# Second-expert weight refills issued by ScalarE on its own DMA queue, in a hybrid encoder layer with a 32-expert MoE

## The chip, the cores and the metric

One core of one Trainium2 chip. The metric is the device time in microseconds (us) of one execution, all of it: from the first load to the last store. The kernel before takes 1111.97 us, the median of 3 runs (1109.78 to 1113.19).

## The reference, cut to what matters

One encoder layer for 256 tokens of 1024 channels, all in float32: a norm, a projection, two mixers (a gated linear recurrence run in both directions, and a convolution module), a projection back, and then a mixture of experts:

```python
n2 = rmsnorm(h) * norm2_w
logits = n2 @ router_w + router_b            # (256, 32)
top 4 of 32 experts per token, gates = softmax of their logits
hdn = x_e @ w1[e] + b1[e]                    # w1[e]: 1024 x 2048
act = min(hdn[:, :1024], 7) * sigmoid(1.702 * ...) * (clip(hdn[:, 1024:], -7, 7) + 1)
y_e = act @ w2[e] + b2[e]                    # w2[e]: 1024 x 1024
h  += sum over the chosen experts of gate * y_e
y   = rmsnorm(h) * final_norm_w
```

Every expert is visited, so that the weights of all 32 of them, 8 MB for w1 and 4 MB for w2 each, are read from HBM once.

## The kernel before

**Front.** For the first 180 us the kernel does the norm, the projections, the two mixers and the router. In that time SyncE (SP) loads the projection weights and, as their places come free, the first expert weights.

**Pairs and steps.** The experts are handled in 16 pairs (2n, 2n+1), each with a block of up to 64 tokens; the two blocks of a pair lie side by side in TensorE's columns. The work of a pair is 8 UP steps (w1) and 4 DOWN steps (w2). Each step multiplies 1 MB of weights of the first expert (k = 0) and 1 MB of the second (k = 1), in 16 matmuls of line L1421. The DOWN steps of pair n - 1 come after the UP steps of pair n. The semaphore `s_mm` counts finished steps, 192 in all. Between steps TensorE gathers the tokens of the next pair (L1363, L1379), transposes (L1440, L1450, L1391) and combines outputs (L1468).

**The ring.** Weights lie in a ring of 18 slots of 1 MB, used as 9 doubles. A unit j is a double: 2 MB of one expert, enough for two steps. Even j belong to first experts, odd j to second ones, and units 2s and 2s+1 feed steps 2s and 2s+1. Units 0 to 8 are loaded during the front. Each later unit j takes the place of unit j - 9 when the step that last reads it has finished:

```python
UNITS = [(n, kind, c // HALF, k) for n, kind, c in STEP if c % HALF == 0 for k in range(2)]
def released(j, side):
    return HALF * ((j - DOUBLES) // 2) + (HALF if side is None else side + 1)
IN_HALVES = set(range(DOUBLES, 4 * DOUBLES)) | set(range(len(UNITS) - 24, len(UNITS)))
```

So one count of `s_mm` releases one refill of a second expert and the next one of a first expert: units 9 and 10, then 11 and 12, and so on. The units of IN_HALVES (9 to 35 and 168 to 191) are moved as two 1 MB transfers (L365), each behind its own step; the others as one of 2 MB (L361). SP walks through all of them in the order of their release: it waits for `s_mm`, issues, and goes on. Its last refill, a half of unit 191, is cut in two (L370), and behind it comes the load of the final norm's weights (L374).

**ScalarE (ACT)** has no part in the refills. Ahead of its loop over pairs (L586) it runs, in program order, `x_copy_first(0)` to `(3)`, the copy of the transposed gates (L583), and `gates_copy(0, 0)` (L564). The last waits for `gates_to_rows(0)`, which TensorE runs after its third step. In the loop it copies gathered tokens (L557), gates (L564), the UP results (L531, L537), takes the sigmoid (L550), and copies the DOWN result (L543).

Of the kernel before, what the change touches and what calls it, by code (L numbers as in the profile page):

```python
# [45 lines left out]
CW = 512  # L46
# [5 lines left out]
PAIRS = E // 2  # L52
# [28 lines left out]
HALF = 2  # L81
# [41 lines left out]
def encoder_layer(nc, x, w_in, w_out, w1, w2, prm, dww, b1, b2, router_w, router_b,  # L123
# [17 lines left out]
    with keep:  # L141
# [146 lines left out]
        def unit_slot(j, side):  # L288

            return HALF * FIRST[j % DOUBLES] + side  # L290

        def done(n, kind, c):

            if isinstance(n, int):
                return STEP[n, kind, c] + 1
            return sum(STEPS) * n + C * kind + c + 1
# [12 lines left out]
        def small(k):  # L309

            return ps[:, (6, 7, 5)[k % 3], 0:T].rearrange("p (a j) -> p a j", j=SUB)

        block = keep.enter_context(nc.Block())


        @block.sync
        def _(sp):
            for t in range(NT):
                sp.dma_start(h[:, t, :], x_v[:, t, :]).then_inc(x_in[t], 16)
            sp.dma_start(ident, consts[:, K_ID:K_ID + P]).then_inc(c_in, 16)  # L320
            sp.dma_start(rows[0:TAPS * CH, 0, :], dww).then_inc(p_in, 16)
            sp.dma_start(rows[0:PRM, 1, :], prm).then_inc(p_in, 16)

            def load_front(pos, src):
                part = slice(4 * (pos % 2), 4 * (pos % 2) + 4)
                sp.dma_start(ring[:, pos % F_SLOTS].rearrange("p (c n) -> p c n", c=4), src[:, part, :])\
                  .then_inc(full[pos % F_SLOTS], 16)

            for i, col in enumerate(W_IN_COLUMNS):
                for pos in (2 * i, 2 * i + 1):  # L330
                    if pos >= F_SLOTS:
                        sp.wait_ge(proj, (pos - F_SLOTS) // 2 + 1)
                    load_front(pos, w_in_v[:, :, col * CW:(col + 1) * CW])
            for i in range(2):
                for pos in (2 * (N_IN + i), 2 * (N_IN + i) + 1):
                    sp.wait_ge(proj, (pos - F_SLOTS) // 2 + 1)
                    load_front(pos, w_out_v[:, :, i * CW:(i + 1) * CW])

            def weight(e, kind, c):

                view = (w1_v, w2_v)[kind]
                return view[e, c] if isinstance(e, int) else view[bass.ds(e, 1), c].rearrange("e p n -> p (e n)")

            for j, side in transfers()[:-1]:
                n, kind, c, k = UNITS[j]
                slot = unit_slot(j, side or 0)
                if j >= DOUBLES:
                    sp.wait_ge(s_mm, released(j, side))
                elif slot < 2 * N_IN - F_SLOTS:
                    sp.wait_ge(proj, N_IN)  # L350
                elif slot < 2 * N_FRONT - F_SLOTS:
                    sp.wait_ge(hprod, H * (3, 5)[slot // 2 - 1])
                elif slot < F_SLOTS:
                    sp.wait_ge(proj, slot // 2 + 1)
                elif slot < 16:
                    sp.wait_ge(prod, N_GROW + 2)
                else:
                    sp.wait_ge(lev, BASE + 1)
                    sp.wait_ge(oms_ps, 1)
                if side is None:  # L360
                    sp.dma_start(ring[:, slot:slot + HALF].rearrange("p s n -> p (s n)"), weight(2 * n + k, kind, c))\  # L361
                      .then_inc(full[slot], 16)
                else:
                    cols = slice(side * 4 * CW, (side + 1) * 4 * CW)
                    sp.dma_start(ring[:, slot], weight(2 * n + k, kind, c)[:, cols]).then_inc(full[slot], 16)  # L365
            j, side = transfers()[-1]
            sp.wait_ge(s_mm, released(j, side))
            for half in range(2):
                slot = unit_slot(j, side)
                sp.dma_start(rows_of(ring[:, slot], half),  # L370
                             rows_of(weight(2 * PAIRS - 1, DOWN, STEPS[DOWN] // HALF - 1)[:, 4 * CW:8 * CW], half))\
                  .then_inc((full[slot], late_in)[half], 16)
            sp.wait_ge(s_mm, released(len(UNITS), None))
            sp.dma_start(wrow, final_w.partition_broadcast(P)).then_inc(fw_in, 16)  # L374
            sp.wait_ge(tabled, 1)
            n_more = sp.value_load(nextra[0:1, 0:1], min_val=0, max_val=EXTRA)
            with sp.If(n_more > 0):
                with sp.Fori(0, XPAIRS) as i:
                    with sp.If(i * 2 < n_more):
                        es = [sp.value_load(table[0:1, 0, bass.ds(i * 2 + k, 1)], min_val=0, max_val=E - 1)  # L380
                              for k in range(2)]
                        for kind in (UP, DOWN):
                            for c in range(STEPS[kind] // HALF):
                                for k in range(2):
                                    xu = 2 * (C // HALF * kind + c) + k
                                    slot = HALF * X_RING[xu % X_DOUBLES]
                                    sp.wait_ge(s_mm, sum(STEPS) * (PAIRS + i) + max(HALF * ((xu - X_DOUBLES) // 2 + 1), 0))
                                    sp.dma_start(ring[:, slot:slot + HALF].rearrange("p s n -> p (s n)"),
                                                 weight(es[k], kind, c)).then_inc(full[slot], 16)
                    sp.nop()  # L390
            sp.wait_ge(y_ok, 1)
            sp.dma_start(out_v[:, 0, :], h[:, 0, :]).then_inc(y_out, 16)
            for half in range(2):
                sp.wait_ge(y_ok, 2 + half)
                cols = slice(half * CW, (half + 1) * CW)
                sp.dma_start(out_v[:, 1, cols], h[:, 1, cols]).then_inc(y_out, 16)
            sp.wait_ge(y_out, 48)
# [18 lines left out]
        def _(act):  # L416
# [108 lines left out]
            def evacuate_glu(n):  # L525
                act.wait_ge(s_mm, done(n, UP, C - 1))
                if isinstance(n, int) and n == 0:
                    act.wait_ge(tabled, 1)
                else:
                    act.wait_ge(s_tg, 2 * n)  # L530
                a.activation(hid[:, 0, :], pair(0), ACT.Copy).then_inc(s_evg, 1)  # L531
# [7 lines left out]
            def evacuate_out(n):  # L539
                act.wait_ge(s_mm, done(n, DOWN, STEPS[DOWN] - 1))  # L540
                if not (isinstance(n, int) and n == 0):
                    act.wait_ge(s_comb, PIECES * n)
                a.activation(y[:], pair(2), ACT.Copy).then_inc(s_evo, 1)  # L543

            def sigmoid(n, hf):
                act.wait_ge(s_glu, 2 * n + hf + 1)
                if not (isinstance(n, int) and n == 0):
                    act.wait_ge(s_act, 2 * (n - 1) + hf + 1)
                part = slice(4 * hf, 4 * hf + 4)
                a.activation(sig[:, part], glu[:, part], ACT.Sigmoid, scale=ALPHA).then_inc(s_sig, 1)  # L550

            def x_copy(n, buf, hf):
                act.wait_ge(s_xps, 2 * n + hf + 1)
                if isinstance(n, int) and n >= 2:
                    act.wait_ge(s_mm, done(n - 2, UP, C - 1))
                src = ps[:, 7, :].rearrange("p (c s) -> p c s", c=4)
                a.activation(xg[:, buf, 4 * hf:4 * hf + 4], src, ACT.Copy)\  # L557
                 .then_inc(s_x, 1)

            def gates_copy(n, buf):  # L560
                act.wait_ge(s_gps, n + 1)
                if isinstance(n, int) and n >= 3:
                    act.wait_ge(s_comb, PIECES * (n - 2))
                a.activation(gsel[:, buf], ps[:, 7, 0:NT * P].rearrange("p (i t) -> p i t", i=NT), ACT.Copy)\  # L564
                 .then_inc(s_gt, 1)
# [17 lines left out]
            a.activation(gT, ps[0:E, 4, 0:T], ACT.Copy).then_inc(gT_sb, 1)  # L583
            x_copy_first(3)
            gates_copy(0, 0)
            for n in range(PAIRS):  # L586
                if n + 1 < PAIRS:
                    for hf in (0, 1):
                        x_copy(n + 1, (n + 1) % 2, hf)
                    gates_copy(n + 1, (n + 1) % 3)  # L590
                evacuate_glu(n)
                evacuate_linear(n)
                for hf in (0, 1):
                    sigmoid(n, hf)
                if n > 0:
                    evacuate_out(n - 1)
            act.wait_ge(tabled, 1)
            n_more = act.value_load(nextra[0:1, 0:1], min_val=0, max_val=EXTRA)
            act.wait_ge(s_comb, PIECES * (PAIRS - 1))
# [1021 lines left out]
```

## Time and profile before

| | |
|---|---|
| median of 3 runs | 1111.97 us |
| the profiled execution, its own time | 1111.73 us |
| span from first to last instruction in it | 1109.8 us |
| TensorE matmuls busy | 1047.2 us (94% of the span) |
| VectorE, ScalarE busy | 315.6 us (28%), 138.1 us (12%) |
| moved by DMA | 426.95 MB, mean 385 GB/s |

The time of the execution and the span differ by 1.9 us, which lie outside the first and the last instruction. Busy shares are averages over stages with different limits: the front, the 16 pairs, and a short end. TensorE's busy time includes time in which its pipelined matmuls overlap, so that a high share does not say that it sets the pace. The DMA share of a stretch is the mean busy share of the core's 16 DMA engines; 1.00 or more means that no engine has a pause.

### The profile page before, as it was taken

Reading aid. Unit: us, or ns where it says so; the run is one execution under the profiler, and the core shown is the slowest. Engines: PE = TensorE matmul, PEld = TensorE weight load, DVE = VectorE, ACT = ScalarE, POOL = GpSimd, SP = SyncE. Lnnn points to the kernel's source line nnn. Section 1 sums busy time; section 2 is a strip of 40 time slices with the busy share of each in tenths; the row PEclk is TensorE's granted clock in tenths of the full one; section 3 lists DMA queues with packets and bytes.
Section 4 is the critical chain, followed back from the end, with each engine's and each line's share of the span. In section 5 each row is a group of like instructions: output and inputs, shape, how many; then the busy total and the mean of one; then the engine's idle time right before and its main releaser. Section 6 shows DMA issues by size and latency. Waiting matters only on the chain.

```text
span 1109.8 us, 13153 instructions
## 1 busy us (share of the span) xinstructions
PE 1047.2 (94%) x5578; PEld 470.8 (42%) x5578; DVE 315.6 (28%) x723; ACT 138.1 (12%) x212; POOL 2.8 (0%) x12
## 2 busy tenths in 40 slices
PE   8999999999999999989899999898998989989987
PEld 7885755443434343434343333333343424333332
DVE  1987563232222212122221212030202121221223
ACT  3012212101010101100101010101010101101012
POOL 1000000000000000000000000000000000000000
PEclk9999999999999999989999999999999999989999
DMA  9942366999999999999999999999999999999993
GB/s 343 355 152 106 154 250 262 415 418 420 421 427 428 428 427 427 429 426 427 429 425 429 428 428 428 428 427 427 428 428 428 426 428 430 423 422 421 421 420 149
DMA packets 47916, 426.95 MB, mean 385 GB/s; under 512 B 5604, under 2 KB 6032, under 8 KB 16880
## 3 DMA queue, kind: packets, MB, share of 16 engines
q1 hardware_dynamic: 46096, 424.32, 91.5%
q10 hardware_dynamic: 1760, 1.75, 0.5%
q8 instruction: 47, 0.77, 0.3%
q14 instruction: 13, 0.11, 0.0%
HBM read 425.01 MB, written 1.05 MB: 384 GB/s over the span
## 4 chain that ended last, share of the span: by engine, by line
PE 69%; DMA 28%; DVE 1%; issue 1%; ACT 1%; SPq 0%; DVEq 0%
PE ps L1421 43%; DMA ring<-in_w 27%; PE ps L1363 5%; PE ps L1117 5%; PE ps L1468 4%; PE ps L1102 2%; DMA ring<-in_w_in 1%; PE ps L1113 1%; PE ps L1201 1%; PE ps L1450 1%; PE ps L1217 1%; PE ps L1440 1%; PE ps L1160 1%; PE ps L1391 1%; PE ps L1379 1%
## 5 line engine op out<-in xcount | busy, mean ns | idle before, releaser
L1421 PE MATMUL ps<-ring,xg 128*64 128x512 f32 x2096 | 480.9, 601 | 17.2 <-DMA ring<-in_w 10.0
L1421 PEld LDWEIGHTS ps<-ring,xg 128*64 128x64 f32 x2096 | 144.3, 137 | 287.9 <-issue 280.1
L1421 PE MATMUL ps<-ring,aT 128*64 128x512 f32 x960 | 227.4, 622 | 29.0 <-issue 27.6
L952 DVE TENSOR_TENSOR glu<-ps,b1T 128x256 f32<-128x256 f32 x64 | 24.2, 420 | 435.7 <-PE ps L1440 435.7
L1421 PEld LDWEIGHTS ps<-ring,aT 128*64 128x64 f32 x960 | 75.1, 142 | 157.3 <-issue 155.0
L991 DVE TENSOR_TENSOR h<-h,ps 128x512 f32<-128x512 f32 x64 | 44.0, 688 | 235.0 <-PE ps L1468 235.0
L557 ACT ACTIVATE xg<-ps 128x512 f32<-128x512 f32 x30 | 17.9, 597 | 426.0 <-PE ps L1363 426.0
L1468 PE MATMUL ps<-y,gsel 128*128 128x512 f32 x128 | 70.7, 640 | 0.0
L1363 PEld LDWEIGHTS ps<-sel,n 128*128 128x128 f32 x480 | 55.8, 191 | 24.3 <-issue 24.3
L1363 PE MATMUL ps<-sel,n 128*128 128x128 f32 x480 | 61.5, 281 | 0.0
L1117 PE MATMUL ps<-nT,ring 128*128 128x256 f32 x256 | 56.6, 381 | 0.0
L1117 PEld LDWEIGHTS ps<-nT,ring 128*128 128x128 f32 x256 | 48.2, 190 | 6.5
L691 DVE SCALAR_TENSOR_TENSOR ring<-ring,dwT 128x256 f32<-128x256 f32 x120 | 47.8, 475 | 0.0
L550 ACT ACTIVATE sig<-glu 128x512 f32<-128x512 f32 x32 | 20.1, 630 | 202.9 <-DVE glu L963 202.9
L1468 PEld LDWEIGHTS ps<-y,gsel 128*128 128x128 f32 x128 | 19.4, 188 | 50.4 <-issue 50.4
L1102 PE MATMUL ps<-nT,ring 128*128 128x256 f32 x128 | 28.0, 380 | 2.6 <-DMA ring<-in_w_in 2.6
L1440 PEld LDWEIGHTS ps<-cst,hid 128*128 128x128 f32 x128 | 16.7, 195 | 26.3 <-issue 26.3
L1102 PEld LDWEIGHTS ps<-nT,ring 128*128 128x128 f32 x128 | 24.2, 190 | 6.2 <-issue 3.0
L531 ACT ACTIVATE hid<-ps 128x1024 f32<-128x1024 f32 x16 | 16.4, 1023 | 83.3 <-PE ps L1421 83.3
L952 DVE TENSOR_TENSOR lin<-ps,b1T 128x256 f32<-128x256 f32 x64 | 24.0, 416 | 8.1 <-PE ps L1450 8.1
L1450 PEld LDWEIGHTS ps<-cst,hid 128*128 128x128 f32 x128 | 18.8, 189 | 16.7 <-issue 16.7
L1440 PE MATMUL ps<-cst,hid 128*128 128x128 f32 x128 | 22.8, 300 | 0.0
(205 smaller groups left out, 480.5 us busy)
## 6 DMA issues: line engine op xcount, KB each, us to landing
ring<-in_w SPq DMA_DIRECT2D x141, 2048.0 KB, 30.9
ring<-in_w SPq DMA_DIRECT2D x101, 1024.0 KB, 17.5
ring<-in_w_in SPq DMA_DIRECT2D x14, 1024.0 KB, 15.8
ring<-in_w_out SPq DMA_DIRECT2D x4, 1024.0 KB, 9.2
h<-in_x SPq DMA_DIRECT2D x2, 512.0 KB, 4.1
ring<-in_w SPq DMA_DIRECT2D x2, 512.0 KB, 24.7
nrow<-in_norm_w ACTq DMA_DIRECT2D x1, 512.0 KB, 13.7
ring<-in_final_w SPq DMA_DIRECT2D x1, 512.0 KB, 21.1
```

Of the source, the lines that this page charges most:

```text
L550: a.activation(sig[:, part], glu[:, part], ACT.Sigmoid, scale=ALPHA).then_inc(s_sig, 1)
L557: a.activation(xg[:, buf, 4 * hf:4 * hf + 4], src, ACT.Copy)\
L691: ins = w.scalar_tensor_tensor(out=acc[:, c, :], in0=u[:, c, tap:tap + T], scalar=wt, in1=acc[:, c, :], op0=ALU.mult, op1=ALU.add)
L952: last = w.tensor_tensor(dst[:, :, at], src[:, :, at], b1T[:, part, bass.ds(es[k], 1)].to_broadcast([P, 4, BLK]), ALU.add)
L991: w.tensor_tensor(h[:, t, cols], h[:, t, cols], ps[:, bank, :], ALU.add).then_inc(s_sum, 1)
L1102: last = mm(ps[:, order, 0:T], ring[:, 2 * i + k // 4, (k % 4) * CW + c * P:(k % 4) * CW + (c + 1) * P], nT[:, k, :], start=(k == 0), stop ...
L1117: last = mm(ps[:, base + part // 2, o:o + T], wt[c][:, part * P:(part + 1) * P], nT[:, c, :], start=(c == 0), stop=(c == C - 1))
L1363: last = mm(ps[:, 7, c * P:(c + 1) * P], n2[:, t, d:d + P], sel[:, t, :], start=(t == 0), stop=(t == NT - 1))
L1421: last = mm(ps[at, bank, :], x[:, chunk, at], ring[:, slot, part * CW:(part + 1) * CW], start=(chunk == 0), stop=(chunk == C - 1))
L1440: last = tr(ps[:, 6, c * P:(c + 1) * P], chunk_of(hid[:, GLU], 4 * hf + c), ident)
L1450: last = tr(ps[:, 6, c * P:(c + 1) * P], chunk_of(hid[:, LIN], 4 * hf + c), ident)
L1468: mm(ps[:, bank, :], gsel[:, buf, t, :], y[:, half * CW:(half + 1) * CW], start=True, stop=True)\
```

## The change

SP leaves out every refill (j of 9 or more) with k = 1, except the very last one, and keeps those of first experts, the units 0 to 8 and everything else. ScalarE gets a helper `refill(n, kind, c)`, which waits until step (n, kind, c) has finished and then issues whatever second-expert transfers that step releases, through ScalarE's own DMA queue. The calls stand in ScalarE's loop over pairs, between its copies and sigmoids. The bytes moved, their sizes and their places in the ring stay the same. That is 28 halves of units 9 to 35, 66 whole units, and 23 halves of units 169 to 191, 117 issues in all. The sigmoids of pair n come between the refills of the DOWN steps; those of pair 0 between the first UP refills of pair 1.

```diff
--- before.py
+++ after.py
@@ -310,6 +310,11 @@
 
             return ps[:, (6, 7, 5)[k % 3], 0:T].rearrange("p (a j) -> p a j", j=SUB)
 
+        def weight(e, kind, c):
+
+            view = (w1_v, w2_v)[kind]
+            return view[e, c] if isinstance(e, int) else view[bass.ds(e, 1), c].rearrange("e p n -> p (e n)")
+
         block = keep.enter_context(nc.Block())
 
 
@@ -336,14 +341,11 @@
                     sp.wait_ge(proj, (pos - F_SLOTS) // 2 + 1)
                     load_front(pos, w_out_v[:, :, i * CW:(i + 1) * CW])
 
-            def weight(e, kind, c):
-
-                view = (w1_v, w2_v)[kind]
-                return view[e, c] if isinstance(e, int) else view[bass.ds(e, 1), c].rearrange("e p n -> p (e n)")
-
             for j, side in transfers()[:-1]:
                 n, kind, c, k = UNITS[j]
                 slot = unit_slot(j, side or 0)
+                if j >= DOUBLES and k == 1:
+                    continue
                 if j >= DOUBLES:
                     sp.wait_ge(s_mm, released(j, side))
                 elif slot < 2 * N_IN - F_SLOTS:
@@ -583,17 +585,44 @@
             a.activation(gT, ps[0:E, 4, 0:T], ACT.Copy).then_inc(gT_sb, 1)
             x_copy_first(3)
             gates_copy(0, 0)
+            def refill(n, kind, c):
+
+                count = done(n, kind, c)
+                for j, side in transfers()[:-1]:
+                    if j >= DOUBLES and UNITS[j][3] == 1 and released(j, side) == count:
+                        slot = unit_slot(j, side or 0)
+                        m, kind_in, c_in_unit, k = UNITS[j]
+                        act.wait_ge(s_mm, count)
+                        if side is None:
+                            act.dma_start(ring[:, slot:slot + HALF].rearrange("p s n -> p (s n)"),
+                                          weight(2 * m + k, kind_in, c_in_unit)).then_inc(full[slot], 16)
+                        else:
+                            cols = slice(side * 4 * CW, (side + 1) * 4 * CW)
+                            act.dma_start(ring[:, slot], weight(2 * m + k, kind_in, c_in_unit)[:, cols])\
+                               .then_inc(full[slot], 16)
+
             for n in range(PAIRS):
+                for c in range(4):
+                    refill(n, UP, c)
+                    if n == 1 and c < 2:
+                        sigmoid(0, c)
+                for hf in (0, 1):
+                    refill(n, UP, 4 + hf)
+                    if n + 1 < PAIRS:
+                        x_copy(n + 1, (n + 1) % 2, hf)
+                refill(n, UP, 6)
                 if n + 1 < PAIRS:
-                    for hf in (0, 1):
-                        x_copy(n + 1, (n + 1) % 2, hf)
                     gates_copy(n + 1, (n + 1) % 3)
+                refill(n, UP, 7)
                 evacuate_glu(n)
                 evacuate_linear(n)
-                for hf in (0, 1):
-                    sigmoid(n, hf)
-                if n > 0:
-                    evacuate_out(n - 1)
+                if n == 0:
+                    continue
+                for c in range(STEPS[DOWN]):
+                    refill(n - 1, DOWN, c)
+                    if c - (n + 1 < PAIRS) in (0, 1):
+                        sigmoid(n, c - (n + 1 < PAIRS))
+                evacuate_out(n - 1)
             act.wait_ge(tabled, 1)
             n_more = act.value_load(nextra[0:1, 0:1], min_val=0, max_val=EXTRA)
             act.wait_ge(s_comb, PIECES * (PAIRS - 1))
```

## Rows read from the trace of the kernel before

**Rows 1.** The page: the span in 40 slices, and the chain that ended last.
```profile
DMA  9942366999999999999999999999999999999993
GB/s 343 355 152 106 154 250 262 415 418 420 421 427 428 428 427 427 429 426 427 429 425 429 428 428 428 428 427 427 428 428 428 426 428 430 423 422 421 421 420 149
...
PE 69%; DMA 28%; DVE 1%; issue 1%; ACT 1%; SPq 0%; DVEq 0%
```

**Rows 2.** Windows: stretch, busy us (instructions) of each engine, PEclk, DMA share, GB/s.
```profile
829.00:888.00 59.00, 55.61 (x252) 21.70 (x250) 11.77 (x28) 5.80 (x8) 0.00 (x0) 0.97 1.00 427
...
1006.00:1030.00 24.00, 24.00 (x112) 8.26 (x110) 4.34 (x9) 4.22 (x5) 0.00 (x0) 1.00 1.02 422
```

**Rows 3.** Same view, two-us stretches around the first refill.
```profile
184.00:186.00 2.00, 2.00 (x12) 0.76 (x13) 0.00 (x0) 0.64 (x2) 0.00 (x0) 1.00 0.88 299
186.00:188.00 2.00, 2.00 (x11) 0.49 (x7) 0.00 (x0) 0.00 (x0) 0.00 (x0) 1.00 1.01 426
...
192.00:194.00 2.00, 2.00 (x12) 0.65 (x10) 0.83 (x4) 0.38 (x1) 0.00 (x0) 1.00 1.03 434
```

**Rows 4.** Page, section 6: DMA issues, KB each, median us to landing.
```profile
ring<-in_w SPq DMA_DIRECT2D x141, 2048.0 KB, 30.9
ring<-in_w SPq DMA_DIRECT2D x101, 1024.0 KB, 17.5
```

**Rows 5.** Line L365, three single issues: duration ns, start us.
```profile
L365 SPq DMA_DIRECT2D ring<-in_w x1: 328/328/328, 183.2 to 183.2; - x1
...
L365 SPq DMA_DIRECT2D ring<-in_w x1: 327/327/327, 188.1 to 188.1; - x1
...
L365 SPq DMA_DIRECT2D ring<-in_w x1: 328/328/328, 192.7 to 192.7; - x1
```

**Rows 6.** ScalarE in order of time, 190 to 206 us.
```profile
193.09 0.38 ACT L564 ACTIVATE gsel<-ps 128x256 f32<-128x256 f32 x1 [3.51 <-PE ps L1391]
203.27 0.60 ACT L557 ACTIVATE xg<-ps 128x512 f32<-128x512 f32 x1 [9.79 <-PE ps L1363]
```

**Rows 7.** ScalarE's own DMA issues of line L518: duration ns.
```profile
L518 ACTq DMA_DIRECT2D xg<-in_b x2: 340/390/439, 171.9 to 172.3; - x2
```

**Rows 8.** Windows while SP's queue runs alone, then beside ScalarE's (q10).
```profile
10.00:14.00 4.00, 4.00 (x24) 3.61 (x23) 2.01 (x7) 1.25 (x4) 0.00 (x0) 1.00 1.05 387
14.50:17.50 3.00, 3.00 (x15) 2.49 (x14) 0.12 (x1) 1.65 (x3) 0.00 (x0) 1.00 1.05 389
```

**Rows 9.** DMA queues over 14.5 to 17.5 us: packets, MB, share.
```profile
q10 hardware_dynamic: 259, 0.62, 55.4%
q1 hardware_dynamic: 262, 0.53, 47.0%
```

**Rows 10.** The last second-expert halves (L365), and the final norm's weights (L374): ns, start; landing.
```profile
L365 SPq DMA_DIRECT2D ring<-in_w x1: 2132/2132/2132, 1052.7 to 1052.7; - x1
DMA to landing us min/median/max: 27.3/27.3/27.3
...
L374 SPq DMA_DIRECT2D ring<-in_final_w x1: 4307/4307/4307, 1072.6 to 1072.6; - x1
DMA to landing us min/median/max: 21.1/21.1/21.1
```

**Rows 11.** TensorE in order of time, from the last pair's DOWN steps.
```profile
1080.10 3.65 PE L1421 MATMUL ps<-ring,xg 128*64 128x512 f32 x16 [0.66 <-DMA ring<-in_w]
1083.68 1.98 PE L1468 MATMUL ps<-y,gsel 128*128 128x512 f32 x4
1085.60 3.65 PE L1421 MATMUL ps<-ring,xg 128*64 128x512 f32 x16
...
1094.58 3.60 PE L1542 MATMUL ps<-ring,xg 128*64 128x512 f32 x16
```

**Rows 12.** L365 issues: those up to 330 us, then all.
```profile
L365 SPq DMA_DIRECT2D ring<-in_w x54: 327/328/1202, 183.2 to 309.6; - x54
...
L365 SPq DMA_DIRECT2D ring<-in_w x101: 327/432/7708, 183.2 to 1063.9; - x101
```

## The prediction

> **What bounds the kernel now.** I read the page's 40 slices first. From the eighth slice on the DMA line stands at 9 and the rate lies between 415 and 430 GB/s until the last slice [rows 1]. The windows then say whether the 16 engines have any pause. They have none: their share is about 1.00 in a pair of the middle at 427 GB/s, and 1.02 near the end at 422 GB/s [rows 2]. The chain that ended last gives TensorE 69% and DMA 28% [rows 1], which would point to TensorE. It is followed back through whichever released the last instruction, though, and while TensorE uses up the full ring it never has to wait. The windows decide it: as the DMA engines never pause after 184 us, whatever is taken from their stream comes back only at its end. I take the time as three parts: a front up to the first refill, one unbroken stream of weights, and a tail of TensorE behind the last landings.
>
> The stream's ends can be read. SP issues the first refills when TensorE's first three steps end, at 183.2, 188.1 and 192.7 us [rows 5]. The share of 0.88 in the stretch 184 to 186, and 1.01 behind it, puts the first byte at 184.2 us, 1.1 us after the issue [rows 3]. The last to land are the final norm's weights, issued at 1072.6 and landed 21.1 us later, at 1093.7 [rows 10]. A half (1024 KB [rows 4], 1.049 MB) at 422 GB/s takes 2.5 us, a whole unit at 427 takes 4.9 us.
>
> **The change part by part.** *Issues.* SP loses 117 issues and ScalarE gets them. Its own issues took 0.34 to 0.44 us [rows 7], so it gains some 47 us of work, in an engine that is 12% busy. Ahead of the UP evacuation of a pair stands one issue of 0.4 us. In pairs from 1 on TensorE has a DOWN step ahead of it then; in pair 0 it is held 0.4 us longer at 218 us, which the stream hides. If that cover were gone, it would cost 0.4 us once. `evacuate_out` has an UP step of 3.6 us as cover. I cost all this at nothing. SP's queue loses waiting instructions only.
>
> *Where ScalarE stands when the first refills fall due.* The loop over pairs begins behind `gates_copy(0, 0)`, which waits for work that TensorE does after its third step. It runs at 193.09 us for 0.38 us, and the next ScalarE instruction is 10 us later [rows 6]. So the halves of unit 9, released at 183.2 and 188.1, and that of unit 11, released at 192.7, are issued from 193.5 us on. At 183 us no DMA is queued: the nine first units have long landed, and the stream begins only with these refills. In the meantime SP's queue has one half to move per step. The first one occupies 184.2 to 186.7; the next is issued at 188.1 and has its first byte at 189.2; that one ends at 191.7; the third starts at 193.8. The pauses are 2.5 and 2.1 us, together 4.6 us. ScalarE's halves join from 194.6 us, and from there on the engines have more queued than before. The stream before had no pause to give back, so it ends at 1098.3 instead of 1093.7. A lower bound for this term is 4.0 us, if the slower stretches before 200 us hid a small pause; an upper one is 5.
>
> *Two queues beside each other.* Before, one queue is served in order. Where ScalarE's queue q10 and SP's q1 both had work, from 14.5 to 17.5 us, they moved 262 and 259 packets: they take turns, packet by packet [rows 9]. The refills of both queues have equal rows, so each queue gets half the rate. The total rate there was 389 GB/s against 387 for SP alone [rows 8], so I change it by nothing. These packets are of 4 KB and less, and those of the experts are of 8 and 16 KB, so I keep 1% (9 us of 907) both ways for the range.
>
> *What is late next.* When q10 begins, q1 has moved 2 MB and q10 nothing. From then on both get equal work per step and equal service. Their backlog only grows: SP's issues of halves run from 183.2 us (behind step 1) to 309.6 (behind step 28) [rows 12], so TensorE frees 2 MB every 126.4 / 27 = 4.7 us, and the engines need 5.0. So q1 never runs dry and q10 never catches up. A step needs both halves, so it waits for q10. In the middle this costs nothing: TensorE waits sooner and longer, but both queues stay filled. At the tail it counts. From 183 us on q1 gets 91 units of 2 MB, the last half of unit 191 and the 0.5 MB norm weights: 183.5 MB. Q10 gets 92 units less that half: 183 MB. With 2 MB of lead q1 is empty when q10 still has 1.5 MB. The last three on q10 are both halves of unit 189 and the first of 191. Counting back from 1098.3: 2.5 us for the last, 1.25 us for half of the one ahead of it, and 2.5 us for its other half at half the rate. So the first half of unit 189 lands at 1092.0. Before it was issued at 1052.7 and landed 27.3 us later, at 1080.0 [rows 10], and TensorE's step, the first DOWN step of the last pair, began on it at 1080.1 [rows 11]. This is 12.0 us later.
>
> *What follows it.* Behind that step TensorE has no wait for a DMA: steps of 3.65 us and combinations of 1.98 us follow each other until the last step begins at 1094.6 [rows 11]. After the change it would ask for the second half of 189 at 1097.6 (5.5 us after 1092.1), which lands at 1095.8, and for that of 191 at 1103.1, which lands at 1098.3. So the rest moves as it is, by 12.0 us, of which 4.6 are the pauses at the start and 7.4 the order at the tail.
>
> The sum is made against the profiled execution: 1111.7 + 12.0 = 1123.7 us; that execution is 0.2 us from the median of the three, so the same number stands against the median, 1.1% more.
>
> **The rivals.** *The pauses stay, the lag goes.* If q1 runs dry at times in the first hundred us, q10 catches up. Then q10 ends when q1 has 0.5 MB left, 1.25 us before 1098.3, and the half of 189 lands 10 us before that, at 1087.0: 7.0 us later, 1118.7 us. For it speaks that the stream is barely fed at first; against it, the 4.7 against 5.0 us.
>
> *ScalarE is not late.* If its first refills went out with SP's, there would be neither pauses nor lag. Only the sharing at the tail stays: the half lands at 1093.7 - 11.25 = 1082.5, that is 2.4 us later, 1114.1 us. Against it stands the gates copy at 193.09 [rows 6]. The same time results if the 4.6 us and the lag are made good in some other way. The Trainium skill (DMA: Bandwidth & Descriptors, section "Issuing engines are not separate DMA queues") says that DMAs of all issuing engines run on the same 16 engines, so that a second issuer saves only issue time; read alone, it would give the time of before. The trace agrees that the rate doesn't rise [rows 8]; what that sentence leaves to the kernel is when each queue gets its work.
>
> *Two queues raise the rate.* The best two us of the refills ran at 434 GB/s [rows 3]. If the whole stream did, 907 us x (1 - 427/434) = 14.6 us would be gained and 1123.7 would become 1109.1; from 432.7 GB/s, 1.3% more, it decides against a slowdown, and with a smaller loss at the start it would be faster. The even turns at 389 against 387 speak against it. The same page (section "Where 436 GB/s comes from") puts the ceiling of the ports at 435 GB/s, by which no rate could give more than 1107 us beside my loss; no run here shows that ceiling.
>
> *ScalarE is held in its issues, or interleaving costs rate.* SP's issues of halves took up to 7.7 us, with a median of 0.43 [rows 12]: near the tail they took 2.1 us each, with 27.3 / 2.5, about 11 halves, in flight [rows 10]. If ScalarE were held so, its copies and sigmoids would be too, and TensorE with them. The longest hold added once gives 1131 us. Against it: second experts own 9 of 18 slots, so q10 holds 9 halves at most. The 1% of rate gives 1133 us.
>
> **How the numbers follow.** About 0.3% (3.3 us) is what a measurement here can tell from no change. Forecast, 1123.7 with a range of its own from 1120 to 1128: 0.42. Lag gone, 1118.7: 0.15. ScalarE not late or loss made good, 1114.1: 0.13, within 0.3%. Higher rate: 0.14, of which 0.10 faster and 0.04 within. Held or costly interleaving, 1131 to 1133: 0.16. That makes 0.10 faster, 0.17 same, 0.73 slower. The range of 1109 to 1133 leaves out the faster part and the end of the last case.
>
> **What would show it.** Right: refills issued by ScalarE from 193.5 us on and a DMA share near 0.5 over 184 to 194 us, then 1.01 with 427 GB/s; second-expert landings later than those of first experts issued with them, by up to 10 us; TensorE waiting for the ring from well before the middle; the first half of unit 189 landing near 1092. Wrong: a middle rate off 427 GB/s by more than 1%; q1 and q10 taking turns unevenly; ScalarE issues of 2 us and more; a tail in which first experts land last.

## The result and the profile after

The changed kernel takes 1115.70 us, the median of 8 runs (1114.07 to 1119.61), against 1111.62 us of 8 runs of the kernel before. The ratio is 1.0046, 95% interval 1.0034 to 1.0057: 5.1 us slower (3.8 to 6.3). It is formed from the runs timed beside each other; the two medians lie 4.1 us apart, which is inside that interval. The direction was right and the time lies in the stated range; the forecast of 12 us was more than twice too large.

The profiled execution took 1114.07 us, only 2.3 us more than that of before. Its front happened to be shorter: the first refill went out at 180.6 us instead of 183.2. So I count both traces from there. Before, the first half of unit 189 lands 1080.0 - 183.2 = 896.8 us behind the first refill [rows 5, 10]; after, 902.2.

Windows of the changed kernel (columns as in [rows 2]): a pair of the middle, near the end, and the first 10 us behind the first byte.
```profile
829.00:888.00 59.00, 55.83 (x254) 21.67 (x251) 11.77 (x28) 5.80 (x8) 0.00 (x0) 0.97 1.01 428
1006.00:1030.00 24.00, 24.00 (x113) 8.33 (x110) 3.66 (x8) 4.61 (x6) 0.00 (x0) 1.00 1.01 421
...
181.50:191.50 10.00, 10.00 (x51) 3.81 (x51) 0.94 (x5) 1.40 (x4) 0.00 (x0) 1.00 0.66 223
```

The middle runs at 428 GB/s (427 before [rows 2]), the end at 421 (422). Only the start differs: a share of 0.66 and 223 GB/s over its first 10 us. The kernel before has 0.99 and 403 GB/s there:
```profile
184.10:194.10 10.00, 10.00 (x52) 3.82 (x51) 0.93 (x5) 1.40 (x4) 0.00 (x0) 1.00 0.99 403
```

ScalarE of the changed kernel, 184 to 206 us, in order of time:
```profile
190.49 0.38 ACT L566 ACTIVATE gsel<-ps 128x256 f32<-128x256 f32 x1 [3.51 <-PE ps L1420]
190.50 8.56 ACTq L601 DMA_DIRECT2D ring<-in_w  x5
200.67 0.60 ACT L559 ACTIVATE xg<-ps 128x512 f32<-128x512 f32 x1 [9.79 <-PE ps L1392]
```

The copy of [rows 6] comes 9.9 us behind the first release, as before, and the first ScalarE refill comes behind it. SP meanwhile has one half to move per step. Over the first 20 us the rate is 317 GB/s against 403 in the kernel before. That is 1.7 MB less moved, or 4.1 us at 420 GB/s.

The changed kernel's last wanted halves, as in [rows 10]: unit 189 (L601, ScalarE) and the norm's weights (L376), each with its time to landing.
```profile
L601 ACTq DMA_DIRECT2D ring<-in_w x1: 362/362/362, 1049.3 to 1049.3; - x1
DMA to landing us min/median/max: 33.5/33.5/33.5
...
L376 SPq DMA_DIRECT2D ring<-in_final_w x1: 466/466/466, 1062.7 to 1062.7; - x1
DMA to landing us min/median/max: 31.6/31.6/31.6
```

The first lands at 1082.8, the second at 1094.3, that is 913.7 us behind the first refill, against 1093.7 - 183.2 = 910.5 before. So the last landing is 3.2 us later, and the half that starts the tail lands 5.4 us later. The 2.2 us between them are the order of landings. TensorE of the changed kernel then goes on as in [rows 11], without a wait for a DMA:
```profile
1082.88 3.65 PE L1450 MATMUL ps<-ring,xg 128*64 128x512 f32 x16 [0.67 <-DMA ring<-in_w]
1086.46 1.98 PE L1497 MATMUL ps<-y,gsel 128*128 128x512 f32 x4
...
1097.36 3.60 PE L1571 MATMUL ps<-ring,xg 128*64 128x512 f32 x16
```

Two DMAs that one release (567.3 us, the middle) gives to the two queues, ScalarE's (L597) and SP's (L363); then another such pair of halves near the tail (1044.2 us; L601, L367):
```profile
L597 ACTq DMA_DIRECT2D ring<-in_w x1: 362/362/362, 567.3 to 567.3; - x1
DMA to landing us min/median/max: 30.7/30.7/30.7
L363 SPq DMA_DIRECT2D ring<-in_w x1: 328/328/328, 567.3 to 567.3; - x1
DMA to landing us min/median/max: 22.9/22.9/22.9
...
L601 ACTq DMA_DIRECT2D ring<-in_w x1: 362/362/362, 1044.2 to 1044.2; - x1
DMA to landing us min/median/max: 33.6/33.6/33.6
L367 SPq DMA_DIRECT2D ring<-in_w x1: 327/327/327, 1044.2 to 1044.2; - x1
DMA to landing us min/median/max: 34.8/34.8/34.8
```

In the middle ScalarE's queue is 7.8 us behind; near the tail it is 1.2 us ahead. The lag that was to cost 5 us at the tail is gone by then, and it did not stay as it was in between either. The queue rows show where it went. They give packets, MB and share as in [rows 9], for the changed kernel from its first refill at 180.6 us up to 225, 340, 950 and 1000 us:
```profile
q1 hardware_dynamic: 1152, 8.39, 48.0%
q10 hardware_dynamic: 1065, 7.82, 42.1%
...
q1 hardware_dynamic: 4201, 33.97, 51.7%
q10 hardware_dynamic: 4119, 30.79, 46.3%
...
q1 hardware_dynamic: 13066, 163.14, 50.2%
q10 hardware_dynamic: 13122, 161.90, 49.7%
...
q10 hardware_dynamic: 14285, 173.32, 50.0%
q1 hardware_dynamic: 14229, 172.87, 50.0%
```

SP's lead is 2.1 MB when q10 begins, 0.6 MB at 225 us, 3.2 at 340, 1.2 at 950 and -0.4 at 1000. Two things move it.

*SP's queue runs dry.* Over 194.6 to 197.4 us and over 358.7 to 362.5 us the queue rows have nothing of weight for q1 (no row in the first, four packets in the second). ScalarE's queue moves its backlog alone:
```profile
q10 hardware_dynamic: 157, 1.16, 99.5%
...
q10 hardware_dynamic: 115, 1.62, 100.3%
q1 hardware_dynamic: 4, 0.00, 0.1%
```

The longest such spells last 3.0 us from 194.5, 1.4 us from 223.8 and 4.1 us from 358.6 us, and the lead shrinks in each. SP's queue has by then moved all that SP had issued up to 2 us before. Its next transfers, issued at 194.1, 221.8 and 359.2 us, have their first byte some 3.4 us later, beside ScalarE's backlog; the very first refill, with both queues idle, had it after 1.0 us. Why it takes longer there is not shown. Ahead of the last spell TensorE itself had sat idle for 3.3 us before its step at 347.0 us, so that SP's next release came 16.9 us behind the one before.

*The rows are of two sizes.* The changed kernel over 325 to 337 us, when SP's transfers are already whole units and ScalarE still moves the last halves:
```profile
q1 hardware_dynamic: 217, 3.28, 64.2%
q10 hardware_dynamic: 217, 1.87, 37.1%
```

Then over 966 to 979 us, when SP moves halves again while ScalarE's queue still holds whole units:
```profile
q10 hardware_dynamic: 302, 3.29, 59.8%
q1 hardware_dynamic: 302, 2.16, 39.9%
```

The counts are equal each time, the bytes are not: the engines take turns by packet, and a row of a whole unit is a packet of 16 KB, a row of a half one of 8 KB. (The counts include 47 and 70 short packets, so that the mean lies below the row size.) The queue that holds whole units gets nearly two thirds, 64% and 60% of the bytes here. The Trainium skill (DMA: Bandwidth & Descriptors, section "Queues, rings and completion order") says that each engine goes round its queues at packet granularity; the 217 and 302 agree.

The size of both jumps follows. ScalarE's units are one more than SP's ahead of either transition (28 early halves against 26), so at each its queue has the lead and one unit, 2.1 MB, still to move in the old row size. At the first it moves them while SP moves twice as much: the lead grows from 0.6 by 0.6 + 2.1 to 3.3 MB (3.2 read). At the second SP moves half as much: from 1.2 the lead shrinks by (1.2 + 2.1) / 2 to -0.4 MB (-0.4 read).

### The profile page after: what moved, and what is told of

The parts are those of the page before. It is cut to its first block, busy times and chain, and to the rows that moved or that the text cites. A ratio compares the mean times of both kernels' runs of the same rounds, so it can differ in the third digit from the quotient of the medians.

```text
span 1112.2 us, 13153 instructions
## 1 busy us (share of the span) xinstructions
PE 1044.5 (94%) x5578; PEld 469.5 (42%) x5578; DVE 315.7 (28%) x723; ACT 138.1 (12%) x212; POOL 2.8 (0%) x12
## 4 chain that ended last, share of the span: by engine, by line
PE 68%; DMA 28%; issue 1%; DVE 1%; ACT 1%; SPq 0%; DVEq 0%; ACTq 0%
PE ps L1450 42%; DMA ring<-in_w 27%; PE ps L1392 5%; PE ps L1146 5%; PE ps L1497 4%; PE ps L1131 2%; DMA ring<-in_w_in 1%; PE ps L1142 1%; PE ps L1230 1%; PE ps L1479 1%; PE ps L1246 1%; PE ps L1469 1%; PE ps L1189 1%; PE ps L1420 1%; PE ps L1408 0%
## 5 line engine op out<-in xcount | busy, mean ns | idle before, releaser
L1450 PE MATMUL ps<-ring,aT 128*64 128x512 f32 x960 | 224.3, 615 | 28.3 <-issue 26.9
```

The source lines that it names most:

```text
L1450: last = mm(ps[at, bank, :], x[:, chunk, at], ring[:, slot, part * CW:(part + 1) * CW], start=(chunk == 0), stop=(chunk == C - 1))
```

## The experiments

Two theories stood at first. A: there are two separate costs, the pauses at the start (ScalarE's first refills late) and the order at the tail. B: the second queue itself costs time, wherever it starts. All times are medians; the ratio, with its 95% interval, is to the kernel before, timed beside each, and the us behind it are that ratio applied to the median of the kernel before.

**On time.** The first three refill calls move up between ScalarE's first copies.
```diff
             x_copy_first(1)
+            refill(0, UP, 0)
             x_copy_first(2)
...
+            refill(0, UP, 1)
             x_copy_first(3)
+            refill(0, UP, 2)
             gates_copy(0, 0)
```


> The changed kernel, with ScalarE's first three refill calls moved up between its first copies, so that they go out with SP's at the first three steps. Theory A (two separate costs: pauses of the stream at the first refills, worth about 3 us net, and the order of landings at the tail, worth about 2 us, since the two queues are level there): no pause before 194 us, second and first experts' halves of one release land together, +2 us against the kernel before (1113.7). Theory B (the cost comes from the second queue itself, through ScalarE's waits or the sharing, not from when it starts): +5 us as in the changed kernel (1116.7).

Measured 1114.67 us, 1.0033 (1.0020 to 1.0045), 3.7 us. Less than the 5.1 of the changed kernel, as A has it, but more than A's 2, and the two intervals (2.2 to 5.0 and 3.8 to 6.3 us) overlap. The traces, compared at the end of this section, part them more clearly. In its trace ScalarE issues with SP:
```profile
183.00 0.37 ACTq L594 DMA_DIRECT2D ring<-in_w  x1
184.08 0.38 ACT L575 ACTIVATE xg<-ps 128x256 f32<-128x256 f32 x1 [4.29 <-PE ps L1412]
184.36 0.36 ACT L602 ACTIVATE gsel<-ps 32x256 f32<-32x256 f32 x1
187.89 0.37 ACTq L594 DMA_DIRECT2D ring<-in_w  x1
```

**Later.** The refills behind the first five steps wait until after the first gather copy.
```diff
                 for c in range(4):
-                    refill(n, UP, c)
+                    if n > 0:
+                        refill(n, UP, c)
...
                     if n + 1 < PAIRS:
                         x_copy(n + 1, (n + 1) % 2, hf)
+                    if n == 0 and hf == 0:
+                        for c in range(5):
+                            refill(0, UP, c)
```


> The changed kernel, with ScalarE's refills behind the first five steps held back until it has done the first gather copy of pair 1 (about 203 us), so that the suspected cost is larger. Theory A: pauses behind each of the first five steps, about 8 us together instead of 4.6, so 3.5 to 4 us more than the changed kernel: +9 us against the kernel before (1120.5), the queues level again at the tail. Theory C (the lead that SP's queue gets at the start stays to the tail, as the prediction on record had it): the lead grows by 2 MB as well, 5 us more in the tail, +14 us. Theory B: +5 us, no change.

Measured 1121.56 us, 1.0097 (1.0075 to 1.0118), 10.8 us: more than A's 9, less than C's 14, far from B. Over the 24 us behind its first byte the share is 0.73 and the rate 268 GB/s:
```profile
181.40:205.40 24.00, 24.00 (x129) 10.71 (x127) 6.62 (x23) 2.00 (x5) 0.00 (x0) 1.00 0.73 268
```

The kernel before has 407 GB/s over the same 24 us. The 3.3 MB between them are 7.9 us at 420 GB/s, A's 8. In the tail the two queues are level again, as A has it and C does not: SP's lead is 2.1 MB at 950 us (162.88 against 160.78) and less than 0.1 MB at 980.

**Tail with SP.**
```diff
-                if j >= DOUBLES and k == 1:
+                if DOUBLES <= j < 168 and k == 1:
                     continue
```
and the same bound in `refill`.


> The changed kernel, with the second experts' refills of units 169 and up given back to SP, so that the tail is served by one queue in the order of release. Theory A: the 2 us of the order at the tail go, the 3 us of the start stay: +3 us (1114.7). Theory B or a tail that does not count: +5 us (1116.7).

Measured 1112.68 us, 1.0020 (1.0008 to 1.0033), 2.2 us: the order at the tail counts for some 3 us of the 5.1, where A put it at 2. The intervals (0.9 to 3.7 and 3.8 to 6.3 us) only just part the two kernels.

**Both edits.**


> Both edits: first refills on time, and units 169 and up with SP; the 66 whole units and the early halves of second experts stay with ScalarE. Theory A: both costs gone, within 0.3% of the kernel before (1111.7 plus or minus 1). Theory B: still +3 to +5 us, since 94 of 117 issues are ScalarE's.

Measured 1112.11 us, 1.0011 (0.9998 to 1.0023), 1.2 us. The larger part is gone. But "on time" and "both" each stand over 1 us above theory A, though the interval of "both" reaches down to no loss at all. Both have a slow step in pair 0. TensorE of this kernel, in order of time, and the window of that step (PEclk is the column of 0.68):
```profile
214.08 1.98 PE L1521 MATMUL ps<-y,gsel 32*128 32x512 f32 x4
216.85 5.35 PE L1454 MATMUL ps<-ring,xg 128*64 128x512 f32 x16 [0.79 <-ACT hid L539]
```
```profile
216.80:222.10 5.30, 5.25 (x16) 1.79 (x16) 0.00 (x0) 0.00 (x0) 0.00 (x0) 0.68 1.01 422
```

The issue behind UP step 7 stands ahead of the evacuation that TensorE waits for. The pause grows from 0.33 to 0.79 us, and in this trace the granted clock then falls to its lower level, 1.2 GHz, for a part of the step: it lasts 5.35 us instead of 3.65. That this is what was left (F, against G: the second queue costs a little all along) is taken up further below.

**Equal packets.** All refills are made halves, in the kernel before (the control) and in the changed one, so that no packets of unequal size meet.
```diff
-IN_HALVES = set(range(DOUBLES, 4 * DOUBLES)) | set(range(len(UNITS) - 24, len(UNITS)))
+IN_HALVES = set(range(DOUBLES, len(UNITS)))
```


> The kernel before with every refill from unit 9 on moved as two halves, none whole: the control for the next run, in which no packets of different size meet. The rate of the middle falls from 427 to the 421 GB/s of the halves, 1.4% of some 660 us: +9 us against the kernel before (1119) on every theory.

Measured 1119.59 us, 1.0090 (1.0073 to 1.0108), as expected.

> The changed kernel with every refill from unit 9 on as two halves. Theory D (the queues take turns by packet, so that the lag of ScalarE's queue is moved only where 8 KB packets of one meet 16 KB packets of the other; where whole units give way to halves near the tail it was won back there): with equal packets throughout, the 7 us lag of the start lasts to the tail, and the run is 3.2 + 2.1 + 3.5 = about 9 us slower than the control before it. Theory E (a queue that lags is levelled by itself, because SP's queue runs dry whenever TensorE waits): the lag is gone by the middle and the run is 5 us slower than the control, as the changed kernel is against the kernel before.

Measured 1126.95 us, 1.0154 (1.0137 to 1.0171), 7.4 us above its control; 5.1 separates the pair with mixed sizes. Two pairs of halves of one release in its trace (L601 ScalarE, L367 SP), one in the middle, one at the tail:
```profile
L367 SPq DMA_DIRECT2D ring<-in_w x1: 328/328/328, 624.2 to 624.2; - x1
DMA to landing us min/median/max: 32.2/32.2/32.2
L601 ACTq DMA_DIRECT2D ring<-in_w x1: 362/362/362, 624.2 to 624.2; - x1
DMA to landing us min/median/max: 35.9/35.9/35.9
...
L367 SPq DMA_DIRECT2D ring<-in_w x1: 328/328/328, 1054.7 to 1054.7; - x1
DMA to landing us min/median/max: 32.1/32.1/32.1
L601 ACTq DMA_DIRECT2D ring<-in_w x1: 362/362/362, 1054.7 to 1054.7; - x1
DMA to landing us min/median/max: 35.8/35.8/35.8
```

The lag is 3.7 us in the middle and 3.7 us at the tail: with equal packets it stands still from there on, as D has it, and the tail pays for it. Its size was 7 us by D and is 3.7. The rest is given back in the first 45 us of the refills, where SP's queue runs dry for 3.1 us from 194.4 us and for 1.2 us from 224.1 us, the latter behind the slow step of pair 0. After that SP's lead keeps its size: 24.15 against 23.59 MB up to 300 us, 188.12 against 187.54 up to 1080 us. So E's levelling exists, at places where SP's queue runs dry, and is no rule of the middle.

**Halves for the last four units only.** Here `len(UNITS) - 24` becomes `len(UNITS) - 4` in both kernels.


> The kernel before with only the last four units moved in halves instead of the last 24: control for the next run. 40 MB more at 427 instead of 421 GB/s would give back 1.4 us, and the coarser landings near the tail take up to 3 us: -1 to +3 us against the kernel before, on every theory.

> The changed kernel with only the last four units in halves, so that there are hardly any 8 KB packets of SP's queue beside 16 KB ones of ScalarE's ahead of the tail. Theory D: the lag of 7 us of the middle lasts into the tail, second experts land last, about 9 us slower than the control before it. Theory E: level at the tail, 5 us slower than the control.

Measured 1114.67 us, 1.0037 (1.0022 to 1.0052), and 1120.53 us, 1.0094 (1.0077 to 1.0112). The difference, 5.9 us, lies between D's 9 and E's 5 and decides nothing by itself. The lag did last longer, 9.6 us where unit 181 lands, but even four units in halves take it back before the tail. D's turns by packet give just that. At the transition ScalarE's queue still has the lead and one unit to move in long rows, while SP's moves half as much in short ones, and two units of halves on each side are room enough for it. From 1.5 MB (173.86 against 172.40 up to 1000 us) the lead should shrink by (1.5 + 2.1) / 2 to -0.3 MB; it reads -0.2 (188.98 against 189.22 up to 1075 us). So D's expectation for this run missed, while its mechanism held.

**The evacuation of pair 0 first.**
```diff
-                refill(n, UP, 7)
+                if n > 0:
+                    refill(n, UP, 7)
                 evacuate_glu(n)
                 evacuate_linear(n)
+                if n == 0:
+                    refill(n, UP, 7)
```
First with both edits from above, then with "on time" alone, then alone on the changed kernel.


> Both edits of the run e4_both (first refills on time, units 169 and up with SP), and in pair 0 the refill behind UP step 7 issued after the two evacuations instead of ahead of them. Theory F (what was left, 1.2 us, comes from pair 0: the issue holds the evacuation by 0.4 us, TensorE pauses 0.8 instead of 0.3 us and then runs one step at half its clock, so that a thinly fed stream pauses): pause 0.3 us, clock 1.00 in the step behind it, 0.0 to +0.3 us against the kernel before (1110 to 1110.5 beside 1110.1). Theory G (94 issues in ScalarE, or two queues, cost a little throughout): +1.2 us as in e4_both.

Measured 1111.11 us beside 1110.98, 1.0000 (0.9992 to 1.0009). TensorE's pause is 0.33 us again, the clock stays at its upper level and the step lasts 3.65 us:
```profile
216.67 3.65 PE L1457 MATMUL ps<-ring,xg 128*64 128x512 f32 x16 [0.33 <-ACT hid L539]
```
```profile
217.00:222.00 5.00, 5.00 (x26) 2.04 (x24) 1.03 (x4) 1.25 (x1) 0.00 (x0) 1.00 1.01 423
```

G's 1.2 us lies just outside the interval (-0.9 to 1.0 us). Where the slow step cost its time is seen behind it, over 222 to 232 us: "both" first, this kernel second.
```profile
222.00:232.00 10.00, 10.00 (x48) 3.98 (x46) 5.94 (x18) 2.54 (x3) 0.00 (x0) 1.00 0.99 363
...
222.00:232.00 10.00, 10.00 (x46) 3.60 (x44) 6.79 (x19) 1.30 (x3) 0.00 (x0) 1.00 1.02 424
```

The stream of "both" moves 0.6 MB less there, 1.5 us at 420 GB/s. F holds and G falls: 94 issues of ScalarE and the 168 MB that they move cost nothing that can be measured.

> First refills on time and the evacuations of pair 0 ahead of their refill; all 117 issues with ScalarE. Theory F: only the order at the tail is left, +2.3 us (against +3.7 in e1_on_time). Theory G: +3.7 us.

Measured 1112.81 us, 1.0017 (1.0008 to 1.0026), 1.9 us: the order at the tail alone (F had 2.3).

> The changed kernel with only the evacuations of pair 0 put ahead of their refill. Theory F: in this kernel the queues hold 4 us more of work at that point, because of ScalarE's late start, which hides the slow step; so no change against the changed kernel, +5 us, although the slow step itself is gone. If the slow step counts here too: +3.5 us.

Measured 1116.74 us, 1.0053 (1.0037 to 1.0069), 5.9 us: no gain over the changed kernel, as F has it. There the queues hold more work at 217 us, so a late step doesn't reach the stream: the changed kernel, slow step and all, moves 423 GB/s over 222 to 232 us.

**The traces beside the timed runs.** From the start of the first refill to the end of the profiled execution (its span less that start), and the loss against the control:

| kernel | trace, us | loss in the trace | loss in the timed runs |
|---|---|---|---|
| before | 926.6 | | |
| both edits, evacuation first | 927.0 | 0.4 | 0.0 |
| both edits | 927.9 | 1.3 | 1.2 |
| tail with SP | 929.4 | 2.8 | 2.2 |
| on time, evacuation first | 929.5 | 2.9 | 1.9 |
| on time | 930.3 | 3.7 | 3.7 |
| changed kernel | 931.6 | 5.0 | 5.1 |
| changed, evacuation first | 932.3 | 5.7 | 5.9 |
| later | 936.8 | 10.2 | 10.8 |
| all halves: control, changed | 936.9, 944.4 | 7.5 | 7.4 |
| last four units in halves: control, changed | 931.3, 937.6 | 6.3 | 5.9 |

The order is nearly the same by both measures, so differences that single intervals leave open don't rest on one of them alone. The traces are one execution each.

## Why the prediction was right in direction and wrong in size

*What bounds the kernel*: right. In every run the DMA share is 1.01 over 200 to 300 us and from there to the tail, and what was taken from the stream at the start came back at its end.

*The issues cost nothing*: right for the 94 that "both, evacuation first" has in ScalarE, and wrong in one place. The issue ahead of pair 0's evacuation was put at 0.4 us under the stream's cover. It cost TensorE 0.5 us of pause and 1.7 us in the step, with the clock. In the changed kernel the cover held (putting the evacuation first gained nothing); in "on time", without the late start's backlog, it didn't (3.7 against 1.9 us).

*The pauses*: right in place and cause. The first ScalarE refill came 10 us behind its release. Of the 4.6 us, the rates of the first 20 us show 4.1 lost (the forecast's own lower bound was 4.0), and the last landing is 3.2 us later. Where the 0.9 us between these two were made good is not shown. The run "both", which has the start on time, shows the pauses gone, and "later" makes them larger.

*Equal turns, no change of rate*: right as to packets and rate, 217 packets each and 428 against 427 GB/s. What it added, "The refills of both queues have equal rows, so each queue gets half the rate", is wrong at the two transitions.

*The step that failed* is "q1 never runs dry and q10 never catches up", and with it the 7.4 us of the tail. Both halves of it fail. Q1 did run dry, three times in the first 180 us of the refills: its lead fell from 2.1 to 0.6 MB by 225 us and, behind the first transition, from 3.2 to 1.3. The forecast had argued from 4.7 us per step against 5.0. It did not count that q1, served beside q10's backlog, gets its first byte 3.4 us behind an issue, and that a TensorE step that waits also holds back q1's next refill. And q10 did catch up, because the sum took equal turns for equal bytes over the whole stream, though the front of this document has IN_HALVES with two sizes of rows. At the late transition, halves of SP's queue met whole units of ScalarE's, and 302 packets each were 2.16 and 3.29 MB. With this the queues were level at the tail, which left the sharing there. The sum gave 2.4 us for that under a rival; 2.2 us were read, and 1.9 measured alone. The terms are then 3.2 + 2.2 = 5.4 us in the traces, 5.1 in the timed runs. With equal packets throughout, what the dry spells left of the lag lasted to the tail, and the tail paid for it.

*The rivals*: "the pauses stay, the lag goes" (7.0 us) had the right picture and half of the reason, that q1 runs dry at times in the first hundred us; the row sizes it did not name. It had 0.15. Of the signs of being wrong, "a tail in which first experts land last" came true, by 1.2 us. A higher rate and held issues didn't occur: no refill that ScalarE issued took longer than 0.67 us. SP's holds of 2 to 7.7 us went too, which gained nothing, since its queue was full while they lasted.

How much the dry spells take differs between traces. The lead stands at 0.6 MB at the end of the early halves where the slow step of pair 0 occurred (the changed kernel, all halves), and at 1.3 to 1.4 MB where it didn't ("tail with SP", four late units, changed with the evacuation first). At the tail the difference is nearly gone where rows of both sizes meet (-0.3 to -0.5 MB). Even the kernels on time, which start level, go to a lead of 2.3 MB at the first transition and back to none at the second, so that a lag in the middle needs no late start.

## What to carry to other kernels

Where the DMA engines already have no pause, moving half of the transfers to a second issuer gained nothing here. It lost at the places where the new issuer's program reaches its first transfer late and where the order of landings matters. So look at these two before all else. Put an issue behind, not ahead of, the instruction that another engine waits for. And when two queues are shared, count packets, not transfers: the queue with the longer rows gets the larger share. And where one consumer frees the places of both, look whether the queue that is ahead runs dry: here that took back most of its lead.

## What the runs showed of the hardware

Turns between two queues go packet by packet, with a whole row of 8 or 16 KB as one packet: 217 to 217 and 302 to 302, with bytes at 1.75 to 1 and 1 to 1.52. In the packet records, where a packet begins within 4 ns of the end of the one before it on its engine, rows of the two queues alternate one by one. A transfer issued on SP's queue about the time when that ran out of work, while ScalarE's still had some, got its first byte 3.4 to 3.6 us later (issues at 194.1, 221.8 and 359.2 us of the changed kernel), against 1.0 us with both idle. A pause of TensorE of 0.79 us in pair 0 was followed by the lower clock in the next step (PEclk 0.68 over it, 5.3 us instead of 3.65) in the traces of the changed kernel and four of its kin, though not in "tail with SP" and not in the changed kernel with four late units in halves, which had the same pause. After 0.33 us it never was, in six traces. And two traces of one kernel family can differ by 4 us in the front alone (180.3 to 184.2 us at the first refill), so that their spans can't be subtracted, while the distances from the first refill on agree with the timed runs within 1.0 us.
